# Two transformer blocks in split precision: order of the high and low products inside a weight block

**Trace summary.** How to read it: one execution, slowest core, us unless ns; L and a number is a source line. 1 busy time by engine, 2 the same in 40 slices (tenths; PEclk the granted TensorE clock), 3 DMA queues, 4 the chain that set the end, 5 groups by cost and what they waited for, 6 DMA issues and landing times.

```text
span 3154.1 us, 55850 instructions
## 1 busy us (share of the span) xinstructions
PE 3087.1 (98%) x24202; PEld 2927.9 (93%) x24202; DVE 2368.9 (75%) x2843; ACT 1334.2 (42%) x1459; POOL 1.8 (0%) x10
## 2 busy tenths in 40 slices
PE   7999999999999999999999999999999999999997
PEld 6899999999999999998988998989889999999997
DVE  4799876688887779999978766644667666777766
ACT  3343344434444443333464334421465444344444
POOL 0000000000000000000000000000000000000000
PEclk9999999999999999999999999999999999999999
DMA  9864444488895877778855763354333575665743
GB/s 399 333 217 169 161 157 149 173 332 348 330 368 196 303 273 274 270 265 295 299 193 199 281 257 147 129 210 163 142 127 131 186 267 190 222 232 205 259 176 137
DMA packets 106418, 722.64 MB, mean 229 GB/s; under 512 B 11677, under 2 KB 15389, under 8 KB 27197
## 3 DMA queue, kind: packets, MB, share of 16 engines
q1 hardware_dynamic: 100368, 703.64, 60.0%
q10 hardware_dynamic: 5806, 15.43, 1.6%
HBM read 712.41 MB, written 6.55 MB: 228 GB/s over the span
## 4 chain that ended last, share of the span: by engine, by line
PE 91%; DVE 6%; ACT 1%; DMA 1%; issue 1%; ACTq 0%; DVEq 0%
PE gemm L1063 40%; PE gemm L1072 20%; PE gemm L1106 11%; PE gemm L1111 6%; PE gemm L1108 1%; PE mix L1063 1%; DVE sb_parts L1820 1%; PE mix L1323 1%; PE mix L1610 1%; DMA sb_arena<-x_t 1%; DVE sb_arena L1875 1%; PE gemm L1239 1%; PE mix L1072 1%; PE mix L1182 1%; DVE sb_arena L1931 1%
## 5 line engine op out<-in xcount | busy, mean ns | idle before, releaser
L554 ACT ACTIVATE sb_parts<-sb_raw 128x2048 fp32r<-128x2048 f32 (+2 forms) x489 | 899.9, 1843 | 1443.3 <-PE gemm L1072 950.3
L1820 DVE TENSOR_TENSOR sb_parts<-sb_raw,sb_parts 128x2048 fp32r<-128x2048 f32 (+2 forms) x489 | 1071.9, 2193 | 303.7 <-PE gemm L1072 149.3
L1063 PE MATMUL gemm<-op_h,sb_parts 128*128 128x256 f32 x7232 | 866.5, 277 | 0.5 <-DVE sb_arena L1967 0.5
L1063 PEld LDWEIGHTS gemm<-op_h,sb_parts 128*128 128x128 f32 x7232 | 843.3, 188 | 2.0 <-issue 0.8
L1072 PE MATMUL gemm<-op_h,sb_parts 128*128 128x256 f32 x3616 | 449.8, 277 | 0.0
L1072 PEld LDWEIGHTS gemm<-op_h,sb_parts 128*128 128x128 f32 x3616 | 429.7, 188 | 0.0
L1106 PE MATMUL gemm<-op_up,sb_parts 128*128 128x512 f32 x1536 | 402.8, 392 | 4.0 <-DVE op_up L2449 4.0
L1106 PEld LDWEIGHTS gemm<-op_up,sb_parts 128*128 128x128 f32 x1536 | 260.0, 188 | 47.0 <-DVE op_up L2449 5.7
L1801 DVE CUSTOM_DVE_ANT_0 sb_raw<-sb_raw,sb_arena,sb_vec 128x2048 f32<-128x2048 f32 x96 | 224.3, 2348 | 1.1
L1111 PE MATMUL gemm<-op_up,sb_parts 128*128 128x256 f32 x1728 | 216.8, 276 | 0.0
L1111 PEld LDWEIGHTS gemm<-op_up,sb_parts 128*128 128x128 f32 x1728 | 210.2, 188 | 5.5
(11 more groups left out here) (366 smaller groups left out, 3504.8 us busy)
## 6 DMA issues: line engine op xcount, KB each, us to landing
sb_raw<-stream SPq DMA_DIRECT2D x597, 1024.0 KB, 4.9
sb_raw<-stream SPq DMA_DIRECT2D x64, 704.0 KB, 4.5
sb_arena<-stream SPq DMA_DIRECT2D x14, 1024.0 KB, 8.4
sb_arena<-stream SPq DMA_DIRECT2D x10, 768.0 KB, 8.2
sb_raw<-stream SPq DMA_DIRECT2D x6, 768.0 KB, 7.7
sb_arena<-c_rows ACTq DMA_DIRECT2D x3, 1024.0 KB, 7.5
bias_rows<-sb_arena ACTq DMA_DIRECT2D x1, 2304.0 KB
sb_arena<-x_t ACTq DMA_DIRECT2D x4, 512.0 KB, 19.0
```

The costliest lines, as they stand in the source:

```text
L554: act.activation(parts[:, b % 2, 0, 0:kt, :], slot_of(slot)[:, 0:kt, :], ACT.Copy).then_inc(hi_ready, 1)
L1063: ins = pe.matmul(out, l, r, start=(opens and i == 0 and x is xh), stop=False, skip_group_check=True)
L1820: dve.tensor_tensor(parts[:, b % 2, 1, 0:kt, :], slot_of(slot)[:, 0:kt, :], parts[:, b % 2, 0, 0:kt, :].bitcast(F32), ALU.subtract).then_i ...
```

**Timings so far.**

| | before |
|---|---|
| median of 3 runs | 3160.76 us (3157.38 to 3161.64) |
| profiled execution | 3155.91 us, span 3154.1 us |
| TensorE matmuls | 3087.1 us busy, 98% of the span, 24202 |
| weight loads | 2927.9 us, 93%, 24202 |
| VectorE | 2368.9 us, 75% |
| ScalarE | 1334.2 us, 42% |
| granted TensorE clock, mean | 0.995 |

**Reference program.**

```python
def first_block(x, ...):
    h = rms_norm(x, mix_norm_pre[l]) * (1.0 + sc1) + sh1
    a_q, a_f, a_i, a_g, b_q, b_k, b_v, c_a, c_g = split_cols(h @ w_in[l], IN_SPLITS)
    ...
    gates = jax.nn.sigmoid(h @ w_gate[l] + b_gate[l]).reshape(Bsz, S, N_BRANCH, D)
    merged = (gates[:, :, 0] * (ya @ w_a_out[l]) + gates[:, :, 1] * (yb @ w_b_out[l])
              + gates[:, :, 2] * (yc @ w_c_out[l]))
    x = x + g1 * rms_norm(merged @ w_o[l], mix_norm_post[l])
    h = rms_norm(x, mlp_norm_pre[l]) * (1.0 + sc2) + sh2
    y = jnp.square(jax.nn.relu(h @ w_up[l])) @ w_down[l]          # 2048 -> 8192 -> 2048
    return x + g2 * rms_norm(y, mlp_norm_post[l])

def conv_ffn(h, w_up, conv_w, conv_b, w_down):                   # of the second block
    u = dwconv3(h @ w_up, conv_w, conv_b)                        # 2048 -> 2 x 5632
    gate, val = jnp.split(u, 2, axis=-1)
    return (jax.nn.silu(gate) * val) @ w_down
```

**Change tried.** Inside a `gemm_T` block, each tile's three matmuls follow each other. The waits for `hi_ready`, for the bank and for `taken` (low part made) all stand ahead of the first matmul; `hi_used` is given by the last tile's second matmul, `block_done` by the last matmul. Blocks of `gemm_T_threes` keep the old order, as do all other kinds of block.

```diff
--- before.py
+++ after.py
@@ -1083,8 +1083,27 @@
                 return (out, True, [(lambda w, x, k=k: (w[:, kw + k - k0, :], x), op[:, 0, k, cols], op[:, 1, k, cols])
                                     for k in range(k0, k1)])
 
+            def tile_by_tile(b, op, kt, waits):
+
+
+                out, (hi, lo) = bank(b)[:, 0:S], (parts[:, b % 2, part] for part in range(2))
+                slot, uses = use(G_AT[b])
+                pe.wait_ge(hi_ready, b + 1)
+                if NTH[b] > 0:
+                    pe.wait_ge(bank_read[BANK[b]], NTH[b])
+                pe.wait_ge(taken[slot], uses + 1)
+                for k in range(kt):
+                    if k in waits:
+                        pe.wait_ge(*waits[k])
+                    pe.matmul(out, hi[:, k, :], op[:, 0, k, :], start=(k == 0), stop=False, skip_group_check=True)
+                    ins = pe.matmul(out, hi[:, k, :], op[:, 1, k, :], start=False, stop=False, skip_group_check=True)
+                    if k == kt - 1:
+                        ins.then_inc(hi_used, 1)
+                    ins = pe.matmul(out, lo[:, k, :], op[:, 0, k, :], start=False, stop=(k == kt - 1), skip_group_check=True)
+                ins.then_inc(block_done, 1)
+
             def gemm_T(b, op, it=0, dn=0, cols=slice(0, S), kt=KT, waits={}):
-                product(b, [features(bank(b)[:, 0:cols.stop - cols.start], op, 0, kt, cols)], it, dn, waits=waits)
+                tile_by_tile(b + it * 4, op, kt, waits)
 
             def gemm_T_threes(b, op):
```

**Effect.** The kernel now needs 4.3% more time.

The changed kernel takes 3295.44 us (median of 4 runs, 3292.57 to 3298.86) against 3159.07 us for the kernel before (4 runs in the same comparison): a ratio of 1.0431, 95% interval 1.0418 to 1.0445, or 136 us more.

The account below looks back on a forecast made before the run. The prediction took TensorE, 98% busy, to bound the kernel. Added waits of 29 + 13 + 27 + 20, about 89 us, gave a forecast of 3248 us, between 3200 and 3290, with slower at 91%.

Parts of the forecast that it names:

- the joint loop: Reordered blocks: early low-weight wait and late `hi_used` together leave two buffers one block time for the whole refill.
- The loop in the second up projection: Second feed-forward: refill brings block b+2 about 0.7 us late per two blocks; 84 blocks make about 29 us.
- The step that failed: Inside the reordered blocks: no product or weight load removed, only two waits move; no time added for slower products.
- the loop: First feed-forward: slightly shorter refill chain, 0.4 us late per pair, 0.2 us for each of 61 blocks, 13 us.
- sixteen blocks with a double reduction on VectorE: First feed-forward: two 2.35 us reductions delay the next low split by 1.5 to 2 us each, some 27 us.
- The other stages: Merge stage, output projection and blocks beside the mixers: an estimated 20 us together.
- The other side: Refill runs inside 5.44 us and later operand waits help stage starts: about 3150 us; faster 4%, within 0.2% 5%.

**Why the prediction was right in direction and too small in size.**

**The main cause.** The reordering makes a weight block want its low half at its first product and give its high buffer back at its 47th of 48 products. With two buffers, the whole refill (ScalarE's high split, the activation behind it, VectorE's operations and low split) must then fit into the one block between. It does not. Keeping the old order and moving only these two waits gave 3301.1 us against 3158.5; the reordered kernel itself took 3295.4 against 3159.1. With both splits cut to half their tiles, the change costs 18 us instead of 136. The order of the products is not the cause; the two waits that come with it are.

**It takes both.** Moved alone, the return of the high buffer costs 24 us and the wait for the low part 49 us, 73 together, while both cost 143. In the second up projection they cost 4 and 5 us alone and 42 together, and even the 4 us are not shown to come from the late return, since a kernel with no wait moved but shortened splits ran slower in the same place by as much. The prediction argued from the joint loop, and that step held.

**The loop in the second up projection: right, undersized.** The prediction followed one weight buffer: from the start of its block to the high split of the block after next, then through ScalarE and VectorE to that block's start. It forecast 0.7 us more for two blocks (its own rows give 0.63), 29 us in all. The trace shows 11.94 instead of 10.88 us, 1.06 us, and 41 us in the stage. The refill, from the start of the high split to the next block, took 6.06 us where the forecast had 5.9: the difference is the 0.15 us that TensorE needs to start behind the low split. The other part is the step that was missing. The block took 5.88 us from its start to that split, where the forecast's times give 5.62, because TensorE does not come back at its old pace.

**The step that failed: what a stop does to the products behind it.** The prediction's sum counted waits only, and put at nothing that the products themselves could take longer. Ahead of the 254 reordered blocks the wait grew by 71 us, less than the 89 us that it had summed up; but inside the blocks the products took another 47 us. Three parts make that up. The largest is a pace of 0.118 instead of 0.113 us per product: 215 blocks ran at it after the change and 68 before, so 147 x 47 x 0.0044 us = 30 us. The first product behind a stop starts some 0.08 us longer before the second (0.20 us, against 0.113), 7 us for the 92 further blocks with a stop. And behind six of the longest stops the granted clock was at the lower level, for some 90 products at 0.213 us each, 9 us. With only a brief stop put ahead of each block of the old kernel and no refill moved, the kernel took 3268.8 us: 49 us ahead of the blocks, but 61 us inside them, and 251 blocks at the slower pace.

These sums say where the time stands, not what each cause alone would cost. In the second up projection, 23 us stand ahead of the blocks and 18 us inside them; but where the refill sets the loop, slower products of the block between only fill time in which TensorE would have waited. Of its 41 us, some 11 go to the slower products by an estimate of 0.26 us (5.88 less 5.62) for each of 42 pairs.

**The first up projection: less waiting than forecast, but slower products.** The forecast was 13 us for the loop and 27 us for sixteen blocks with a double reduction on VectorE, 40 us of waits. The stage lost 53.8 us, but only 32 of them are waits ahead of blocks. Eleven of the sixteen blocks waited, for 2.1 to 2.5 us and not 1.5 to 2, 25 us in all: VectorE enters the two reductions of 2.35 us right behind a low split and comes out 2.4 us after ScalarE's activation (the Relu) of the block before is there. The other waits add up to 7 us. The remaining 22 us are slower products inside the blocks, 9 of them at the lower granted clock.

**The other stages: an estimate that left one out.** Twenty us were put down for merge, output projection and the blocks beside the mixers, which lost 27 us. The down projections, whose own code is unchanged, were not in the sum and lost 12 us. The late return of the high buffer holds up ScalarE, whose activations make the last tiles of their operand; with that wait moved alone they lost 12.3 us. Of these, 4.8 are longer waits of TensorE for that operand in the second block, and some 5 lie behind three of these waits, where the granted clock was 0.50 for 3.4 us.

**The other side.** That the refill might fit into a block, at about 3150 us, was the strongest case against the forecast. With the splits cut in half it nearly does fit: 3172.5 us. At their real length it does not.

The sum was 89 us where 136 were measured. The range reached to 3290 us, 5 us short: it had no term for slower products and none for the down projections.

**What to carry to other kernels.**

A reordering of products is also a reordering of when each input is first wanted and last used; with two buffers, write both times down and compare the whole refill, through every engine and whatever stands between on them, with what is left of the block. Two moved waits can each cost little in a stage and together a great deal, so test them together. When TensorE ran without a gap, look at the products behind a new stop as well as at the wait: here the time inside the blocks grew by two thirds of what the waits ahead of them grew.

**What the runs showed of the hardware that was not expected.**

- TensorE has two paces for the same products (a 128 x 128 weight load and 256 columns each): one start every 0.113 us or every 0.118 us, at a granted clock of 1.00. A pace mostly holds through a block, and often through several blocks, until TensorE stops; in the kernel before, 68 of the 254 blocks ran at the slower one, and with a stop at each block 251 did. What chooses the pace is open. A stop was mostly followed by the slower one (in the changed kernel in 88 of the 99 blocks that began over 0.15 us behind the product ahead), but 11 of them ran at 0.113. With only the wait for the low part moved, one stop of 0.35 us was followed by 22 blocks at 0.118 without another stop. And one stage, the first quarter of the second up projection, ran at 0.118 with no wait at all, even with shortened splits and every wait in its old place. The Trainium skill, in "TensorE: Matmul & The Clock Gate", section "Back-to-back issue gap", gives N / 2.4 + 2.5 ns for the isolated gap, that of single products and not of a stream with a weight load for each, by which 256 columns would be some 109 ns (an estimate from that page). Both paces measured here are longer, and the measurement decides.
- After 2.11 us of idle TensorE time, the granted clock was 0.52 for the next 3.4 us, with products 0.213 us apart. Not every such wait did this: six of the eleven of over 2 us in the first up projection did, and with the return of the high buffer moved alone three of the four of 2.2 us ahead of the down projections of the second block.
- A stop whose wait is 0.2 us cost 0.54 us per block (5.98 against 5.44 us) in the second up projection, since the first product and the pace behind it changed too.
